# Gate products of two groups in one late unit: pairs in place of singles

**Profile.** One profiled execution on the slowest core, in us unless ns is written; L12 is line 12 of the kernel. 1 busy time (PEld: TensorE's weight loads), 2 busy tenths in 40 slices (PEclk: granted clock), 3 DMA queues, 4 the chain that ended last, 5 costly groups with the idle time before them and its releaser, 6 DMA issues.

```text
span 1382.6 us, 31396 instructions
## 1 busy us (share of the span) xinstructions
PE 1350.9 (98%) x9828; PEld 1254.0 (91%) x9828; DVE 1009.5 (73%) x2172; ACT 885.5 (64%) x1855; POOL 651.4 (47%) x499
## 2 busy tenths in 40 slices
PE   7999999999999999999999999999999999999997
PEld 4798999999999988999999999999988888888886
DVE  6678858888976696489990268888876666666665
ACT  5668765555445656547888687777765555555554
POOL 4896793000005867697999987777720000000000
PEclk9999999999999999999999999999999999999999
DMA  9776565999983643564555554444456656656652
GB/s 345 269 256 225 206 238 191 329 323 326 343 318 107 221 137 101 189 228 155 192 186 185 189 174 157 162 152 164 154 169 196 193 191 193 195 190 192 196 191 83
DMA packets 79287, 283.85 MB, mean 205 GB/s; under 512 B 8821, under 2 KB 8949, under 8 KB 79098
## 3 DMA queue, kind: packets, MB, share of 16 engines
q1 hardware_dynamic: 79226, 283.07, 59.9%
HBM read 281.99 MB, written 1.05 MB: 205 GB/s over the span
## 4 chain that ended last, share of the span: by engine, by line
PE 76%; POOL 9%; issue 8%; DVE 4%; ACT 2%; DMA 1%; POOLq 0%; SPq 0%; DVEq 0%; ACTq 0%
PE psA L1778 19%; PE psA L1782 18%; PE psA L1781 18%; POOL w_lo L564 9%; PE psD L1778 5%; PE psD L1781 5%; PE psD L1782 5%; PE psD L2237 1%; PE psD L2238 1%; DVE arena L1504 1%; ACT w_hi L621 1%; DMA xT<-x 1%; DVE arena L1511 0%; PE psA L1812 0%; DVE arena L1057 0%
## 5 line engine op out<-in xcount | busy, mean ns | idle before, releaser
L621 ACT CAST w_hi<-raw 128x512 fp32r<-128x512 f32 x864 | 530.0, 621 | 416.3 <-PE psA L1778 300.1
L564 POOL TENSOR_TENSOR w_lo<-raw,w_hi 128x512 fp32r<-128x512 f32 x476 | 633.9, 1353 | 344.0 <-ACT w_hi L621 338.4
L1778 PE MATMUL psA<-h_hi,w_hi 128*128 128x256 f32 x1568 | 448.7, 286 | 2.7 <-POOL w_lo L564 2.5
L1781 PE MATMUL psA<-h_lo,w_hi 128*128 128x256 f32 x1568 | 437.9, 279 | 0.0
L1782 PE MATMUL psA<-h_hi,w_lo 128*128 128x256 f32 x1568 | 437.2, 279 | 0.0
L1071 DVE TENSOR_TENSOR w_lo<-raw,w_hi 128x512 fp32r<-128x512 f32 x388 | 266.4, 692 | 152.2 <-ACT w_hi L621 151.1
L1778 PEld LDWEIGHTS psA<-h_hi,w_hi 128*128 128x128 f32 x1568 | 294.9, 188 | 6.7 <-POOL w_lo L564 3.1
L1781 PEld LDWEIGHTS psA<-h_lo,w_hi 128*128 128x128 f32 x1568 | 295.0, 188 | 0.1
L1782 PEld LDWEIGHTS psA<-h_hi,w_lo 128*128 128x128 f32 x1568 | 294.7, 188 | 0.0
L1778 PE MATMUL psA<-w_hi,u_hi 128*128 128x512 f32 x512 | 199.3, 389 | 0.5 <-DVE u_lo L1129 0.5
L1782 PE MATMUL psA<-w_hi,u_lo 128*128 128x512 f32 x512 | 199.2, 389 | 0.0
(11 more groups left out here) (386 smaller groups left out, 2106.8 us busy)
## 6 DMA issues: line engine op xcount, KB each, us to landing
raw<-expert_down SPq DMA_DIRECT2D x128, 512.0 KB, 3.2
raw<-expert_up SPq DMA_DIRECT2D x128, 512.0 KB, 4.3
arena<-ada SPq DMA_DIRECT2D x96, 512.0 KB, 5.2
raw<-gateup SPq DMA_DIRECT2D x44, 512.0 KB, 5.6
raw<-feat SPq DMA_DIRECT2D x28, 512.0 KB, 3.9
raw<-win SPq DMA_DIRECT2D x24, 512.0 KB, 3.3
raw<-down SPq DMA_DIRECT2D x22, 512.0 KB, 5.7
raw<-wout SPq DMA_DIRECT2D x20, 512.0 KB, 3.4
```

Of the source, the lines that this page charges most:

```text
L564: nc.gpsimd.tensor_tensor(w_lo[:, s * HALF:(s + 1) * HALF], raw_half(n), w_hi[:, s * HALF:(s + 1) * HALF].bitcast(F32), ALU.subtract).then ...
L621: nc.scalar.copy(w_hi[:, n % SLOTS * HALF:(n % SLOTS + 1) * HALF], raw_half(n)).then_inc(hi_ready, 1)
L1778: first = mm(o, w[0], m[0], start=start, stop=False, skip_group_check=True)
L1781: mm(o, w[0], m[1], start=False, stop=False, skip_group_check=True)
```

**Old kernel.**

| what | value |
|---|---|
| median of three runs | 1382.64 us (1381.12 to 1383.38) |
| profiled execution, its own time | 1384.36 us |
| span of that profile | 1382.6 us |
| TensorE (PE) busy in the span | 1350.9 us, 98% |
| VectorE (DVE) busy | 1009.5 us, 73% |
| ScalarE (ACT) busy | 885.5 us, 64% |
| GpSimd (POOL) busy | 651.4 us, 47% |
| granted TensorE clock over the span | 0.996 |
| in 862 to 1016 us, inside the late units: PE busy | 154.00 of 154.00 us |
| same stretch: DVE, ACT, POOL busy | 135.56, 121.00, 118.88 us |

**Reference program.**

```python
def block_fn(args):
    hb, ib, gb = args
    u = expert_down[ib]
    act = jax.nn.gelu(jnp.einsum("td,thkd->thk", hb, u), approximate=False)
    v = expert_up[ib]
    return jnp.einsum("thk,thkd->td", gb * act, v)
```

**Modification.** TensorE runs the products of two groups one after the other, behind the first half of every second late unit, where it ran one group behind the first half of each. VectorE writes the one-hots of two groups first, then multiplies two groups of `U` by their gates, then takes two late units' activations. ScalarE's order for a pair is: a split and an activation, one group's `hot_lo`, a split, the other group's `hot_lo`, an activation. The numbers of buffers and banks are unchanged.

```diff
@@ ScalarE
+            def activate_two(t):
+                activate_late()
+                lower_hots(t)
+                split(1)
+                lower_hots(t + GROUP)
+                activate_late(last=True)
             with repeat(act, LATE // 4 - 1, {A.count: 4, halves: 8, hots: 4}) as i:
-                for j in range(4):
-                    activate_late()
-                    lower_hots(i * (4 * GROUP) + (j + 2) * GROUP)
+                for j in range(0, 4, 2):
+                    activate_two(i * (4 * GROUP) + (j + 2) * GROUP)
...
-            for j in range(3):
-                activate_late()
-                if j < 2:
-                    lower_hots(T - (2 - j) * GROUP)
+            activate_two(T - 2 * GROUP)
+            activate_late()
             act.wait_ge(sem("gated"), T // GROUP)
@@ VectorE
-            def group(g, late):
-
-                gate_experts(g * GROUP)
-                one_hots(g * GROUP + 2 * GROUP)
-                multiply_late(late)
+            def two_groups(g, late):
+
+                for k in range(2):
+                    one_hots((g + k) * GROUP + 2 * GROUP)
+                for k in range(2):
+                    gate_experts((g + k) * GROUP)
+                for k in range(2):
+                    multiply_late(late + k)
...
-            for g in range(at):
-                group(g, P - LATE + g)
+            for g in range(0, at, 2):
+                two_groups(g, P - LATE + g)
             with repeat(dve, (N_GROUPS - 2 - at) // TURN, {hots: TURN, gates_n: TURN, late_n: TURN}) as i:
-                for g in range(TURN):
-                    group(i * TURN + (g + at), i * TURN + (P - LATE + at + g))
+                for g in range(0, TURN, 2):
+                    two_groups(i * TURN + (g + at), i * TURN + (P - LATE + at + g))
@@ TensorE
             def spread(_):
 
-                if _ == 1:
-                    return
                 n = groups.n
...
             LATE_TURN = 12
-            for _ in range(LATE % LATE_TURN - 2):
-                unit(A, h_parts, beside=spread)
+            def two_groups(h):
+                if h == 0:
+                    for _ in range(2):
+                        spread(_)
+
+            def unit_pair():
+
+                unit(A, h_parts, beside=two_groups)
+                unit(A, h_parts)
+            unit_pair()
             with repeat(pe, LATE // LATE_TURN, {halves: 2 * LATE_TURN, A.count: LATE_TURN, groups: LATE_TURN}):
-                for _ in range(LATE_TURN):
-                    unit(A, h_parts, beside=spread)
-
-            unit(A, h_parts, beside=lambda _: spread(0))
+                for _ in range(LATE_TURN // 2):
+                    unit_pair()
+
+            unit(A, h_parts, beside=spread)
             unit(A, h_parts)
             stage_ends()
```

**Estimate beforehand.** TensorE was taken to bound the late units: 1382.6 us before, plus 8.4 us of new waits for ScalarE's one-hots, less 1.7 us for fewer returns, gives 1389.3 us, range 1381.5 to 1395.

**Outcome.** The kernel now needs 0.55% more time.

| | before | after |
|---|---|---|
| median of five runs | 1382.9 us | 1391.37 us (1389.41 to 1392.22) |
| span of the profile | 1382.6 us | 1390.4 us |
| PE busy, 862 to 1016 us | 154.00 us | 150.68 us |
| first to last group's first gate matmul | 808.33 to 1016.09 us = 207.76 us | 807.69 to 1023.97 us = 216.28 us |

The change makes the kernel slower: the ratio of the runs is 1.0055, with a 95% interval of 1.0044 to 1.0066, which is 6.1 to 9.1 us; the medians differ by 8.5 us. The two traces differ by 216.28 - 207.76 = 8.5 us between the first gate group and the last, so the whole loss lies in the late units. (The spans differ by 7.8 us only, since the traced run of the changed kernel came to its first gate group 0.6 us earlier.)

A forecast was written before the change was run, and what follows sets the result against it.

The forecast's parts named there:

- TensorE sets the time in the late units: In the stretch where the change acts, TensorE bounds the time: over 154 us no idle time before a product's first matmul.
- The chain through ScalarE: Second group's low one-hots, behind a cast waiting for TensorE, come about 0.28 us late in each of 30 pairs: 8.4 us.
- The last term of the forecast's sum: About 0.04 us, added after the four low one-hots' 1.26 us to reach the second group's operand ready at 2.14 us.
- The way to the other side: ScalarE's low one-hots end within 1.86 us after all: no wait appears, only the 1.7 us gain stays, 1380.9 us.
- The first pair's one-hots are made earlier: At the loop's entry, the first pair's one-hots are made earlier, so the wait was counted only in the loop's 30 pairs.
- The gain from fewer returns: TensorE loses about 0.055 us per return from gate to weight matmuls; 31 of 64 returns saved remove about 1.7 us.
- The net: For the whole kernel, 8.4 us of new TensorE waits less 1.7 us saved on returns, giving 1389.3 us.
- VectorE's new order is harmless: VectorE's two one-hot groups, moved ahead of the multiplies, should be done before ScalarE wants them; no cost counted.

**Why the prediction was right.**

It forecast slower, 1389.3 us in a range of 1381.5 to 1395; the kernel took 1391.4 us where it had taken 1382.9. The main cause of the 8.5 us is a wait of TensorE inside each pair of gate groups: it starts the second group about 0.31 us later than in step (the mean of the 30 pairs of the loop), because ScalarE delivers that group's scaled one-hots too late. ScalarE is late because, in its program order, those one-hots stand behind a cast that may only start once TensorE has begun the first half of the same unit. With the one-hots put ahead of the two casts, and nothing else changed, the kernel took 1382.7 us, as before the change; with them between the two casts, 1381.5 us.

- **TensorE sets the time in the late units: right.** It was busy in all of a stretch of 154 us before and in 150.68 us of it after. This shows a part of the lost time only, since modelled ends of matmuls cover the rest; the starts show the whole: from the first gate group to the last it is 8.5 us longer, as much as the kernel lost.
- **The chain through ScalarE: right, and nearly in size.** Forecast was that the operand is ready 2.14 us after the half began and wanted at 1.86 us, a wait of 0.28 us. The trace shows the second group's start 988.32 - 986.15 = 2.17 us after, and 0.30 us lost in that pair. The last term of the forecast's sum, 0.04 us from the one-hots' end to TensorE's start, came from no row; the trace has 0.06 us. The way to the other side that was named, one-hots ready within 1.86 us, did not come about. Putting one activation of 0.30 us more into the chain raised the wait to 0.59 us and the time to 1399.6 us, as it should if the chain is on the path. The step of four one-hots that it was built on is ordinary: the Trainium skill, "ScalarE: Activation LUTs", section "What ACT_TABLE_LOAD costs", gives 186 ns + 0.833 ns per element for an ACTIVATE, about 93 ns for a pointer operand, and an overlap of about 93 ns back to back. An estimate from these figures is 386 ns for one of 128 elements and 1.26 us for four; the trace agrees, with a mean of 388 ns and 1.26 to 1.27 us for four.
- **"The first pair's one-hots are made earlier", so that this pair costs nothing: wrong, at 0.5 us.** They are made in the last early unit, behind the same kind of waiting cast and an activation, and TensorE lost 0.56 us there.
- **The gain from fewer returns, 31 x 0.055 = 1.7 us: of that order in the trace, hardly seen in the time.** Without the gap a pair takes 6.57 us where two units took 6.64, so 0.07 us are saved per pair, 31 x 0.07 = 2.2 us. Of the variants without the gap two took 0.9989 of the time before (0.9978 to 1.0001 with the one-hots between the casts, 0.9980 to 0.9999 with the pair behind the second half) and one 1.0000 (0.9991 to 1.0009). So the times allow a gain from none to about 3 us. In the traces the stretch from the first gate group to the last, 207.76 us before, is 206.78 us with the one-hots ahead of both casts and 206.27 us with them between the casts, each with 0.6 us still lost in the first pair.
- **The net: somewhat too small, 8.4 - 1.7 = 6.7 us where 8.5 were measured.** The parts that the forecast missed are the first pair (0.5 us) and about 0.04 us more per pair: the loop's period rose by 0.267 us where 0.28 - 0.055 = 0.225 was forecast, 30 x 0.042 = 1.3 us. Of these 0.042 us the larger gap makes 0.027 (0.307 in the mean, for 0.28) and a longer stretch behind the pair 0.033, less 0.018 by which the gain was larger (0.073 for 0.055).
- **VectorE's new order is harmless: right.** Its one-hots ended at least 0.55 us before ScalarE took them up in 26 of the 30 pairs of the loop, and 0.2 us before in four. With the one-hots ahead of both casts ScalarE follows VectorE instead, and in two pairs TensorE lost 0.3 us again.

The Trainium skill, "Perfetto Trace Analysis", section "Optimization Strategy", says that a gap that repeats on the engine that should be saturated can mean too few buffers. Here the waiting cast does wait for one of four slots, but the kernel with the one-hots moved shows that four slots are enough: another order on ScalarE closed the gap with the same four. Whether a fifth would have closed it too was not tried.

**What to carry to other kernels.**

Before two pieces of work are put together on the bounding engine, ask for the second piece when its operand leaves the helper engine, and look in the helper's program order for an instruction that itself waits for the bounding engine: all that stands behind it starts from that event, however idle the helper is on average (ScalarE was busy 118 of 154 us here). The remedy is order, and here it cost nothing: move the urgent work ahead of the waiting instruction, or let the bounding engine ask for it later. Then look which engine comes next before tightening further: with the one-hots moved ahead it was VectorE, and the margin shrank from 1.1 to 0.2 us over the late units; with the pair behind the second half 0.5 us were left at the least.

**What the runs showed that was not expected.**

- The list of waits put only 1.5 us, in eight waits, down to `hot_lo` for TensorE, where some 9.8 us were lost in 31 pairs. The gap is 0.36 us from start to start, but a gate matmul of 0.056 us step carries a modelled duration of 0.22 us, which leaves 0.14 us of visible idle time. The weight loads' idle time (7.3 us by 23 waits in 862 to 1016 us) and the steps from start to start tell it better.
- Among the pairs of the changed kernel the stretch from the second group to the next pair's first is 6.12 us in some and 6.17 us in others; in the kernel with an activation more in ScalarE's chain it is 6.12 us throughout the loop, and 6.11 us in nearly all pairs without a gap of the other kernels. What makes the 0.05 us was not tried.
- VectorE loses about 0.4 us in every sixth pair, once in each turn of its loop of twelve groups (0.66 to 0.69 us idle ahead of its one-hots, for some 0.24). The three gaps that came back in the kernels with the one-hots moved stand in such pairs. What the time goes into was not looked for.
